# Layer 1's latent stream with tokens on partitions from the output projection on

### What is the reference?

```python
y_x = jnp.concatenate([...], axis=-1) @ w_out[i]
x = x + gt1 * rmsnorm(y_x, g_mix_post[i])
...
h = modulate(rmsnorm(x, g_ffn_pre[i]), sh2, sc2)      # rmsnorm(x) * g * (1 + sc2) + sh2
logits = (h @ w_r).astype(jnp.float32)
vals, idx = lax.top_k(logits, TOP_K)                   # 2 of 8 experts
wts = jax.nn.softmax(vals, axis=-1)
for e in range(N_EXPERTS):
    out = out + comb[..., e:e + 1] * swiglu(h, w1e[e], w3e[e], w2e[e])
x = x + gt2 * rmsnorm(out, g_ffn_post[i])
```

### What was edited?

From the projection on, the latent residual and the gated branch are turned to tokens on partitions and added in `htok`, unnormalised and unmodulated. The norm factor of a token goes into the gather mask `selg`, scale and shift of the modulation are applied to the gathered copies, and the logits are computed from `xT` and `hT` with a scaled router matrix plus a shift row, and scaled per token afterwards. The two last modulation chunks (`GATES`) and the output gain are spread over the partitions by products with a row instead of by diagonal matrices, and come after the logits. The sorting of the experts is cut into four parts, which run on VectorE inside expert 0. The cut diff:

```diff
-                        wait_tile(sp, ("mcol", 1, 11) if s == ESLOTS - 3 else ("y", 1, KD - 1))
+                        wait_tile(sp, ("gate", 0) if s == ESLOTS - 3 else ("y", 1, KD - 1))
...
+            def residual_rows(i):
+
+                acc = begin(("xa", i))
+                for j in range(4):
+                    o = CTX + (i // 2) * P
+                    ins = pe.transpose(acc[:, j * P:(j + 1) * P], xT[:, 4 * (i % 2) + j, o:o + P], ident[:])
+                end(ins)
+
+            def branch_rows(half):
+
+                accs = [begin(("xb", 2 * t + half), t) for t in range(TT)]
+                for j in range(4):
+                    m = 4 * half + j
+                    wait_drained(pe, ("y", 1, m))
+                    for t in range(TT):
+                        o = CTX + t * P
+                        ins = pe.transpose(accs[t][:, j * P:(j + 1) * P], hT[:, m, o:o + P], ident[:])
+                        if j == 3:
+                            end(ins)
...
                 for m in range(3):
-                    accs.append(begin(("y", L, m), m))
+                    accs.append(begin(("y", L, m), m + 3 * L))
                     y_products(accs[m], m, range(0, 4))
+                if L:
+                    for i in range(3):
+                        residual_rows(i)
                 for m in range(3):
                     end(y_products(accs[m], m, range(4, KD)))
+                if L:
+                    residual_rows(3)
                 for m in range(3, KD):
                     end(y_products(begin(("y", L, m)), m, range(KD)))
-                last_square(("yss", 2 * L), n)
-                mods("residual" if L == 0 else "last")
-                square_sum(("ssq", 2 * L + 1), KD, n)
...
-            pe.wait_ge(gate_diag_ready, 1)
+            lg = begin(("lg",), 5)
+            pe.wait_ge(router_scaled, 2)
+            for k in range(KD):
+                pe.matmul(lg[:, 2 * TT * NE:(2 * TT + 1) * NE], ones[:], wr_shift[:, k, :], start=(k == 0),
+                          stop=(k == KD - 1), skip_group_check=True)
+
+            acc = begin(("yss", 2))
+            pe.wait_ge(sq_used, squares_used["yss", 2] + KD - 1)
+            for t in range(TT):
+                pe.matmul(acc[:, t:t + 1], tmp[:, 0, t * P:(t + 1) * P], ones[:, 0:1], start=(t == 0), stop=False,
+                          skip_group_check=True)
+            nsq[0] += KD
+            pe.wait_ge(sq_ready, nsq[0])
+            for t in range(TT):
+                ins = pe.matmul(acc[:, t:t + 1], sq[:, (nsq[0] - 1) % 2, t * P:(t + 1) * P], ones[:, 0:1], start=False,
+                                stop=True, skip_group_check=True)
+            end(ins)
+
+            branch_rows(0)
+            branch_rows(1)
+            for side, words in ((0, xT), (1, hT)):
+                for k in range(KD):
+                    for t in range(TT):
+                        o, at_ = CTX + t * P, (side * TT + t) * NE
+                        ins = pe.matmul(lg[:, at_:at_ + NE], words[:, k, o:o + P], wr_scaled[:, k, :], start=False,
+                                        stop=(k == KD - 1), skip_group_check=True)
+            end(ins)
+            for ch in GATES:
+                mod_rows(*ch)
+
+            pe.wait_ge(gate_words_in, 32)
+            pe.wait_ge(row_pick_ready, 1)
+            for i in range(2):
+                acc = begin(("gain", i))
+                end(pe.matmul(acc[:], ones[0:1, :], gate_rows[0:1, 4 * i:4 * i + 4, :], start=True, stop=True))
             for i in range(2):
                 acc = begin(("gate", i))
-                for j in range(4):
-                    ins = pe.matmul(acc[:, j * P:(j + 1) * P], ones[:], gate_diag[:, 4 * i + j, :], start=True,
-                                    stop=True)
-                end(ins)
-
-            acc = begin(("lg",))
-            for k in range(KD):
-                pe.wait_ge(h_ready, 3 * KD + k + 1)
-                for t in range(TT):
-                    ins = pe.matmul(acc[:, t * NE:(t + 1) * NE], hT[:, k, CTX + t * P:CTX + (t + 1) * P], wr[:, k, :],
-                                    start=(k == 0 and t == 0), stop=(k == KD - 1), skip_group_check=True)
-            end(ins)
-            for i in range(4):
-                acc = begin(("ht", i))
-                for j in range(4):
-                    k = 4 * (i % 2) + j
-                    o = CTX + (i // 2) * P
-                    ins = pe.transpose(acc[:, j * P:(j + 1) * P], hT[:, k, o:o + P], ident[:])
-                end(ins)
+                pe.matmul(acc[:], ones[0:1, :], gate_words[0:1, 4 * i:4 * i + 4, :], start=True, stop=False)
+                wait_drained(pe, ("mrow", *GATES[i]))
+                end(pe.matmul(acc[:], row_pick, mrow_last if i else mrow, start=False, stop=True))
...
-            outs_at = at[0]
-
-            def rest():
-
-                at[0] = outs_at
-                for i in range(4):
-                    acc = begin(("out", i))
-                    for j in range(4):
-                        k = 4 * (i % 2) + j
-                        o = CTX + (i // 2) * P
-                        ins = pe.transpose(acc[:, j * P:(j + 1) * P], xT[:, k, o:o + P], ident[:])
-                    end(ins)
-
-            lay_out(nc, pe, "pe", count_of, few_head, few, few_end, mid, mid_end, big, rest)
+            lay_out(nc, pe, "pe", count_of, few_head, few, few_end, mid, mid_end, big, lambda: None)
...
+            def take_residual(i):
+                wait_tile(act, ("xa", i))
+                drains(act.copy(htok[:, i // 2, (i % 2) * 512:(i % 2 + 1) * 512], bank(("xa", i))[:]), ("xa", i))
+
...
+                if L:
+                    act.dma_start(gate_words[0:1], b_mod[1][5 * D:6 * D].rearrange(
+                        "(o k n) -> o k n", o=1, k=KD)).then_inc(gate_words_in, 16)
+                    act.dma_start(gate_rows[0:1], g_ffn_post[1].rearrange(
+                        "(o k n) -> o k n", o=1, k=KD)).then_inc(gate_words_in, 16)
...
+                if L:
+                    for i in range(3):
+                        take_residual(i)
...
-                    if m < KD - 1:
+                    if L or m < KD - 1:
                         gated(("y", L, m), m, L, 2, c0)
-                inverse_rms(("yss", 2 * L), n, D)
-                gated(("y", L, KD - 1), KD - 1, L, 2, c0)
-                take_rows(*MODS["residual" if L == 0 else "last"])
-                for k in range(KD):
-                    act.wait_ge(res_ready, 2 * L * KD + k + 1)
-                    square(xT[:, k, c0:], n)
-                inverse_rms(("ssq", 2 * L + 1), n, D)
+                    if L and m == 2:
+                        take_residual(3)
...
-                modulate(2 * L + 1, L, 3, c0, x_high if L == 0 else None)
...
+            wait_tile(act, ("yss", 2))
+            drains(act.activation(branch_rms, bank(("yss", 2))[:, 0:TT], ACT.Ln, scale=1.0 / D, bias=eps[:]), ("yss", 2))
+            wait_drained(act, ("yss", 2))
+            act.activation(branch_rms, branch_rms, ACT.Exp, scale=-0.5).then_inc(branch_rms_ready, 1)
+            for half in range(2):
+                for t in range(TT):
+                    i = 2 * t + half
+                    wait_drained(act, ("xb", i))
+                    act.activation(norms[:, i, :], htok[:, t, half * 512:(half + 1) * 512], ACT.Square,
+                                   accum_out=token_norms[:, i:i + 1]).then_inc(row_squares, 1)
+            act.wait_ge(row_sums, 1)
+            act.activation(token_rms, token_rms, ACT.Ln, scale=1.0 / D, bias=eps[:]).then_inc(row_ln, 1)
+            act.wait_ge(row_ln, 1)
+            act.activation(token_rms, token_rms, ACT.Exp, scale=-0.5).then_inc(token_rms_ready, 1)
+            take_rows(GATES[0])
             act.wait_ge(logits_in, 2)
...
-            for i in range(4):
-                wait_tile(act, ("ht", i))
-                drains(act.copy(htok[:, i // 2, (i % 2) * 512:(i % 2 + 1) * 512], bank(("ht", i))[:]), ("ht", i))
+            wait_tile(act, ("mrow", *GATES[1]))
+            drains(act.copy(mrow_last, bank(("mrow", *GATES[1]))[:]), ("mrow", *GATES[1]))
+            for name, words in (("gain", gate_rows), ("gate", gate_words)):
+                for i in range(2):
+                    wait_tile(act, (name, i))
+                    drains(act.copy(words[:, 4 * i:4 * i + 4, :],
+                                    bank((name, i))[:].rearrange("p (k n) -> p k n", k=4)), (name, i))
...
-                act.copy(to[:, 4:8, :], ps[5][:].rearrange("p (m t) -> p m t", m=4)).then_inc(xsel_scalar, 1)
+                for j in range(4):
+                    ins = act.activation(xsel[:, 4 + j, :], ps[5][:, j * P:(j + 1) * P], ACT.Identity,
+                                         scale=modv[:, 1, 4, 4 + j, 1:2], bias=modv[:, 1, 3, 4 + j, 1:2])
...
+                    ins.then_inc(xsel_second, 1)
+                    act.wait_ge(xsel_second, e + 1)
```

(239 more changed lines are left out.)

26 lines of the change are left out of this document (13 added, 13 removed).

### What does the profiler show before the change?

The page is one execution under the profiler, slowest core; times in us unless marked ns, Lnnn a source line. Parts: engine busy times, 40 slices in busy tenths (PEclk is TensorE's granted clock), DMA queues, the critical chain, the costliest instruction groups (busy, mean ns, idle before and its releaser), DMA issues.

```text
span 1722.6 us, 21510 instructions
## 1 busy us (share of the span) xinstructions
PE 1630.1 (95%) x8580; PEld 1119.1 (65%) x8580; DVE 940.2 (55%) x1318; ACT 528.6 (31%) x667; POOL 4.0 (0%) x13
## 2 busy tenths in 40 slices
PE   6999999999999999998999999999999999988886
PEld 4688675888888885797878833788348873422222
DVE  6688765544446775699589810898118971100002
ACT  5421334200000005414577601675017740000001
POOL 0000000000000000000000000000000000000000
PEclk9999999999999999999999999999999999999999
DMA  9420976233321326328689999999999999999996
GB/s 337 164 98 1 343 253 227 70 94 95 95 97 37 134 83 213 106 91 294 270 296 370 400 366 420 419 419 421 385 419 420 420 421 416 421 419 420 420 418 267
DMA packets 132571, 476.26 MB, mean 276 GB/s; under 512 B 10626, under 2 KB 41828, under 8 KB 101732
## 3 DMA queue, kind: packets, MB, share of 16 engines
q1 hardware_dynamic: 130640, 474.25, 70.8%
q10 hardware_dynamic: 1812, 0.41, 0.1%
HBM read 473.58 MB, written 1.05 MB: 276 GB/s over the span
## 4 chain that ended last, share of the span: by engine, by line
PE 75%; SPq 9%; DVE 6%; DMA 3%; ACT 3%; issue 3%; ACTq 0%; DVEq 0%; POOL 0%; POOLq 0%
PE ps L949 10%; PE ps L951 10%; PE ps L950 10%; PE ps L1304 8%; PE ps L1419 7%; SPq L816 7%; PE ps L1411 6%; PE ps L1413 6%; PE ps L1354 3%; SPq L820 3%; PE ps L913 2%; PE ps L872 2%; DMA ring<-in_e_w 2%; DMA work<-in_e_w 2%; PE ps L1280 1%
## 5 line engine op out<-in xcount | busy, mean ns | idle before, releaser
L1304 PE MATMUL ps<-ring,work 128*64 128x512 f32 (+1 forms) x1088 | 218.5, 544 | 19.8 <-DMA ring<-in_e_w 17.0
L949 PE MATMUL ps<-ring_rounded 128*128 128x512 f32 (+1 forms) x536 | 190.5, 355 | 2.9 <-DVE norms L2431 1.6
L1304 PEld LDWEIGHTS ps<-ring,work 128*64 128x64 f32 x1088 | 74.4, 136 | 161.0 <-issue 111.5
L2061 DVE TENSOR_TENSOR ring_rounded<-ring,hT_rounded 128x2048 fp32r<-128x2048 f32 (+1 forms) x80 | 165.4, 2086 | 21.1 <-ACT hT_rounded L1943 20.5
L2650 DVE TENSOR_TENSOR norms<-work,ps 128x512 f32<-128x512 f32 (+1 forms) x20 | 11.5, 617 | 282.8 <-PE ps L1304 282.8
L951 PE MATMUL ps<-ring_rounded 128*128 128x512 f32 (+1 forms) x472 | 163.3, 346 | 0.0
L1943 ACT CAST hT_rounded<-ring 128x2048 fp32r<-128x2048 f32 (+1 forms) x80 | 139.5, 1755 | 35.2 <-PE ps L1413 27.8
L951 PE MATMUL ps<-mixT_rounded,ring_rounded 128*128 128x512 f32 x328 | 127.6, 389 | 0.0
L1354 PE MATMUL ps<-ring,mixT 128*64 128x512 f32 x480 | 110.7, 598 | 11.1 <-DMA ring<-in_e_w 11.1
L949 PE MATMUL ps<-mixT_rounded,work_rounded 128*128 128x512 f32 x304 | 118.3, 389 | 0.0
L950 PE MATMUL ps<-hT_rounded,work_rounded 128*128 128x512 f32 x304 | 118.3, 389 | 0.0
(11 more groups left out here) (318 smaller groups left out, 2797.9 us busy)
## 6 DMA issues: line engine op xcount, KB each, us to landing
ring<-in_e_w SPq DMA_DIRECT2D x204, 1024.0 KB, 17.9
ring<-in_e_w SPq DMA_DIRECT2D x112, 768.0 KB, 13.3
ring<-in_w_mod SPq DMA_DIRECT2D x20, 2048.0 KB, 9.7
ring<-in_w_in SPq DMA_DIRECT2D x11, 2048.0 KB, 8.0
ring<-in_w SPq DMA_DIRECT2D x22, 1024.0 KB, 7.9
mixT<-in_e_w SPq DMA_DIRECT2D x18, 1024.0 KB, 20.4
work<-in_e_w SPq DMA_DIRECT2D x18, 1024.0 KB, 20.8
ring<-in_w_mod SPq DMA_DIRECT2D x8, 1024.0 KB, 11.7
```

The costliest lines, as they stand in the source:

```text
L949: pe.matmul(acc, w_high_, x_high_, start=first, stop=False)
L1304: ins = pe.matmul(narrow_bank(w, b)[H * side:H * side + H, 0:n], xsel[:, k, 0:H], words[:, o:o + n], start=(k == 0), stop=(k == KD - 1), s ...
L2061: return dve.tensor_tensor(dst, src, high, ALU.subtract)
```

### What were the times without the change?

| what | value |
|---|---|
| median of three runs (range) | 1728.6 us (1723.86 to 1729.2) |
| the profiled execution: its own time, its span | 1724.4 us, 1722.6 us |
| busy of the span: TensorE, VectorE, ScalarE | 95%, 55%, 31% |
| read from memory over the span | 473.58 MB, 276 GB/s |
| DMA rate, 868 to 995 us, 1075 to 1184 us | 351 GB/s, 419 GB/s |
| load queue waiting for TensorE's product L1419, 795 to 1010 us | 95.5 us in 32 waits, the longest 25.4 us |
| TensorE busy, 813 to 820 us | 5.75 us of 7.00 us |
| granted clock, 828 to 850.6 us, 850.6 to 855.8 us | 1.00, 0.72 |

### What happened to the run time?

The kernel needs nearly the same time, 0.44% more.

The kernel after takes 1733.28 us (median of ten runs, 1727.41 to 1737.01), the kernel before, measured again beside it, 1725.37 us (ten runs, 1719.09 to 1729.64). The ratio is 1.0044 with a 95% interval of 1.0026 to 1.0061: the change is slower by some 7.6 us by the ratio (the two medians lie 7.9 us apart). The profiled execution of the kernel after took 1729.99 us, its span is 1728.1 us; all times in its trace are of that one, which is on the quick side of its ten.

What follows compares the result with a forecast made beforehand. TensorE's products between layer 1's projection and expert 0 were taken as the bound: 22 us against 23.6, scaling 0.5, projection 2, ordering 2 off, so 1 us less; half clock adds some 4 us. Predicted 1731.5 us, between 1721 and 1740.

Steps and rivals of the forecast that it cites:

- 22 us of products at full clock from the projection's end to the counts, against 23.6 us before: Projection's end to slot counts: shift and sums 2.7, transposes 1.8, router 7.2, modulation 3.6, gain and gate 5.4, counts 1.3 us.
- Some 4 us for the clock: Stretch before expert 0: more small products, so some modulation and gate products run at half clock, some 4 us.
- The slower case that I named: TensorE's clock falls during the router products and stays down until the counts: about 9 us more, 1738 us; slower overall 0.34.
- The transposes in the projection add 2 us: Layer 1's output projection: 16 added TensorE transposes cost about 2 us, after filling 1.2 us of idle time.
- Taking the ordering of the experts out of the stretch is worth 2 us, scaling in the copies costs 0.5 us: Before expert 0: VectorE's ordering moves into expert 0, 2 us won; scaling in the gathered copies adds 0.5 us.
- Each microsecond of the stretch should reach the end nearly whole: Projection to expert 0: the weight ring fills and the load queue then waits for TensorE, 95.5 us after that.
- the strongest rival: Account set up after the measurement: products between logits and counts cost time at any clock, 12 us in the trace; no chance given.
- The gap in the loads: Account set up after the measurement: loads wait for modulation slots, 17.3 us, leaving a gap in the weight stream; no chance given.

### Why was the prediction right or wrong?

The predicted time was 1731.5 us with a range of 1721 to 1740 us, and 1733.28 us was measured, but the distance to the kernel before was forecast too small: 1731.5 us lay 2.9 us over the 1728.6 us known then, and 7.6 us (1.0026 to 1.0061 in ratio) were measured. That the time came so close is in part luck: those 1728.6 us, from three runs, were 3.2 us above the median of the ten runs measured later. The likeliest outcome by the forecast, within 0.3% (0.39), did not come; slower had 0.34.

The main cause is the granted clock of TensorE. In the stretch between layer 1's output projection and expert 0 the profiled kernel after runs 20.4 us at the lower of its two levels, 1.2 in place of 2.4 GHz, the kernel before 10.2 us. With the same products in the same order, but with the 8 columns of the router products repeated to 96 and the one-row products of gain and gate put on all 128 rows, 3.4 us at half were left and the ratio to the kernel before went from 1.0044 to 0.9973 (0.9963 to 0.9984), some 12 us. Widening only the router products gave 0.9999 (0.9989 to 1.0009), only the gain and gate products 1.0020 (1.0006 to 1.0034). Each of the two takes away the fall behind its own products. In their single traces the time at half does not add up as the ratios do: 13.5 us are left with only the router products widened, 17.0 us with only the gain and gate products, because the fall that is left gets longer in the one and another short one appears in the other.

The stretch of the profiled executions shortens by 7.9 us of these 12. The rest fits the clock too: the profiled execution of the kernel after, at 1729.99 us one of its quick ones, has a mean clock of 0.990 over its span, its ten runs a median of 0.988. Worked out as an estimate from such medians (2 x (1 - clock) x span at half, half of that lost), the kernel after at 0.988 loses some 9 us more than the kernel before at 0.993 (33 later runs), where 7.6 us were measured, and the widened kernel at 0.996 some 5 us less than the kernel before, where 4.7 us were measured. A step of 0.001 in the clock is 1.7 us in this estimate. Where in the slower runs the further time at half lies, no trace shows.

Point by point:

- **22 us of products at full clock from the projection's end to the counts, against 23.6 us before.** Right: with all products widened and the clock full throughout, this took 21.6 us (838.6 to 860.2 us). In the kernel after it took 28.6 us.
- **Some 4 us for the clock.** This is the term that was mis-sized. I expected one fall, some way into the modulation and gate products. There were two, the first already in the router products and a second behind the one-row products; against the widened kernel they lengthened the products up to the counts by 7.0 us and the rest up to expert 0 by 1.0 us. The slower case that I named, a clock that falls during the router products and stays down until the counts at 1738 us, came near: the clock fell there, but was back at full from 858.4 to 865.3 us before it fell again. The ten runs spread with the clock: the three with the lowest mean clock of the span (0.986) took 1734.44 to 1737.01 us, the two with the highest (0.991) 1727.41 and 1732.39 us.
- **The transposes in the projection add 2 us.** They added 1.2 us: from the start of the last modulation products ahead of the projection to its end it is 33.4 us before and 34.6 us after.
- **Taking the ordering of the experts out of the stretch is worth 2 us, scaling in the copies costs 0.5 us.** Wrong. I took the gather that the ordering holds up to be done 2 us before the ordering ends. Its first half ended at 865.7 us, most of it at half clock, and the ordering at 866.0 us, so only some 0.3 us were to be had. From the counts to expert 0 the kernel before needs 7.3 us and the widened one 7.5 us: scaling in the copies (2.6 us from 874.5 to 877.1 us, where copying took 1.9 us before) costs 0.7 us and takes back what was won.
- **Each microsecond of the stretch should reach the end nearly whole.** Only in part. In the profiled pair expert 0 begins 9.2 us later (2.1 us of it arose before the changed code and is particular to this pair: at the start of those modulation products the kernel after is already 2.1 us behind), expert 2 only 3.3 us later, and the end comes 5.5 us later. Between expert 1 and expert 2 the kernel before loses time that the kernel after does not: TensorE stands still ahead of the sums of expert 1 with no releaser in the profile. First the row of the kernel before:

```profile
1078.28 3.64 PE L1280 MATMUL ps<-work 64*128 64x512 f32 x8 [4.61 <-issue]
```

and of the kernel after:

```profile
1083.23 2.11 PE L1345 MATMUL ps<-work 64*128 64x512 f32 x8 [0.74 <-ACT work L2017]
```

The profile of the kernel before with wide router products has the same stop (4.94 us), the kernels with other forms of the change have none, nor has the kernel before with the gap in its loads (1.63 us of waiting there). Why was not tried; the Trainium skill (Runtime: NRT & Kernel Launch, section "Instruction fetch mechanics") says that a branch taken out of the loaded pages makes the engine wait for its code, and no run here shows whether that is it. The traces would fit: a packet of the instruction queue q8 (0.02 MB) moves between 1075.5 and 1076.0 us, inside the stop of the kernel before and of the one with wide router products, and in the kernel after already at 1071.5 us, while TensorE is busy. After that the stream of weights carries the difference to the end, at 419 to 420 GB/s in both kernels over most of the rest, but at 405 GB/s from 1200 to 1300 us in the kernel before.

The order of the products was the strongest rival: VectorE idles 8.57 us ahead of the counts. With the order unchanged and the clock full the kernel was faster than before, so the order is not what made it slower; what moving the counts ahead would give was not tried. The gap in the loads, built into the kernel before, gave a ratio of 1.0001 (0.9989 to 1.0014): no net cost. Its profile lacks the stop of 4.6 us, so a cost of a few microseconds may be hidden there.

Open is how the 0.27% by which the widened kernel beats the kernel before divide up. Its mean clock is higher (the estimate above gives some 5 us), its stretch is 2.0 us shorter, and the stop at expert 1, which has 3.4 us at half clock around it, is missing; the shares were not separated.

### What carries over to other kernels?

Before replacing full products by ones with few columns or one row, look at what the granted clock does in such a stretch of the trace: busy time does not show it, a second group of the same records that takes 6.76 us in place of 3.64 us does. If the column count hardly moves the time of a record (3.64 us for 32 records of 8 columns, 3.71 us of 96), repeating columns and filling rows costs next to nothing, and here it turned a change that lost 0.44% into one that wins 0.27%. It need not pay everywhere: in the kernel before, router products widened to 96 columns stayed at full clock, but the clock then fell after the counts, 6.8 us at half were left of 10.2, and the ratio was 0.9996 (0.9982 to 1.0010). And a gap in a prefetch stream need not cost its length where the stage behind it leaves the stream room to catch up: here 12 us were made up without a net cost.

### What was not expected of the hardware?

- TensorE's clock fell to half in the middle of work without a gap: from 840.1 to 868.7 us the engine is busy all the time (28.6 us of 28.6 us in the three stretches of the kernel after), and the mean clock is 1.00, 0.58 and 0.80. The Trainium skill (TensorE: Matmul & The Clock Gate, section "HAM oscillation — how this bites in real kernels") lays falls of the clock to gaps in which TensorE is idle; this trace does not agree, and the measurement counts: with 96 in place of 8 columns and 128 rows in place of one, the engine busy as before, the mean clock of the same three stretches is 1.00.
- Mean clock and time go together from run to run: in every kernel here the runs with the lower mean clock tend to be the slower ones. The ten runs of the kernel after have a mean clock of 0.986 to 0.991, the ten with all products widened 0.995 to 0.997 and times of 1718.7 to 1722.4 us, a spread of 3.7 us in place of 9.6 us.
